# x turned by token tile, sums of squares on ScalarE, modulation products with the weights held, rows normalised in pairs of feature blocks

**Profile.** How to read it: one execution, slowest core, us unless ns; L and a number is a source line. 1 busy time by engine, 2 the same in 40 slices (tenths; PEclk the granted TensorE clock), 3 DMA queues, 4 the chain that set the end, 5 groups by cost and what they waited for, 6 DMA issues and landing times.

```text
span 2070.2 us, 28559 instructions
## 1 busy us (share of the span) xinstructions
PE 1985.3 (96%) x11631; PEld 1887.0 (91%) x11631; DVE 769.0 (37%) x1326; ACT 465.9 (23%) x670; POOL 188.3 (9%) x267
## 2 busy tenths in 40 slices
PE   7699999999999999999999977999999999999997
PEld 3499999999999997777999977999999999999997
DVE  2632221222333333223634446423432442343246
ACT  2333221222433432222202112111111111111113
POOL 3401006401000002120000003000000000000000
PEclk9799999999999999999999988999999999999999
DMA  8535334452343246453622220111111111111112
GB/s 255 188 121 163 124 122 132 146 154 66 99 129 103 88 132 164 133 190 108 221 84 84 85 61 21 41 51 41 41 51 41 41 50 41 41 41 51 41 51 87
DMA packets 225074, 200.84 MB, mean 97 GB/s; under 512 B 13155, under 2 KB 202391, under 8 KB 225007
## 3 DMA queue, kind: packets, MB, share of 16 engines
q1 hardware_dynamic: 215886, 166.31, 26.9%
q10 hardware_dynamic: 7721, 29.25, 3.6%
q0 software_dynamic: 1408, 4.46, 0.7%
HBM read 150.19 MB, written 49.92 MB: 97 GB/s over the span
## 4 chain that ended last, share of the span: by engine, by line
PE 93%; DVE 4%; ACT 1%; issue 1%; DMA 1%; DVEq 0%; ACTq 0%; SPq 0%
PE dense L1706 79%; PE misc L1992 2%; PE misc L1979 1%; PE misc L1795 1%; PE misc L1918 1%; PE misc L1922 1%; PE misc L1891 1%; DVE stage L1187 1%; PE misc L1920 1%; PE misc L1820 1%; PE misc L1819 1%; DVE stage L1188 1%; PE misc L1901 1%; DVE act_lo L1194 1%; PE misc L2091 0%
## 5 line engine op out<-in xcount | busy, mean ns | idle before, releaser
L1706 PE MATMUL dense<-act_hi,w_hi 128*128 128x384 f32 (+1 forms) x2808 | 647.1, 338 | 27.1 <-DVE act_lo L1194 24.4
L1706 PE MATMUL dense<-act_lo,w_hi 128*128 128x384 f32 (+1 forms) x2808 | 622.8, 330 | 0.0
L1706 PE MATMUL dense<-act_hi,w_lo 128*128 128x384 f32 (+1 forms) x2808 | 622.3, 330 | 0.0
L1706 PEld LDWEIGHTS dense<-act_hi,w_hi 128*128 128x128 f32 x2808 | 482.4, 189 | 51.4 <-issue 34.5
L1706 PEld LDWEIGHTS dense<-act_hi,w_lo 128*128 128x128 f32 x2808 | 483.7, 189 | 0.0
L1706 PEld LDWEIGHTS dense<-act_lo,w_hi 128*128 128x128 f32 x2808 | 482.3, 189 | 0.0
L1179 DVE TENSOR_TENSOR w_lo<-raw,w_hi 128x1024 fp32r<-128x1024 f32 x139 | 176.7, 1272 | 469.9 <-ACT w_hi L813 469.1
L813 ACT ACTIVATE w_hi<-raw 128x1024 fp32r<-128x1024 f32 x139 | 147.0, 1058 | 396.0 <-PE dense L1706 395.6
L1638 DVE SCALAR_TENSOR_TENSOR hmT<-dense,mod,hmT 128x768 f32<-128x768 f32 x80 | 81.4, 1018 | 69.0 <-PE dense L1706 68.5
L905 ACT ACTIVATE stage<-dense 128x768 f32<-128x768 f32 x52 | 42.2, 811 | 285.3 <-PE dense L1706 285.2
L1706 PE MATMUL dense<-a_lo,w_hi 128*128 128x384 f32 (+1 forms) x480 | 106.3, 329 | 0.0
(11 more groups left out here) (295 smaller groups left out, 1550.3 us busy)
## 6 DMA issues: line engine op xcount, KB each, us to landing
z_scratch<-stage ACTq DMA_DIRECT2D x52, 544.0 KB, 2.7
raw<-in_w_in_dram SPq DMA_DIRECT2D x53, 512.0 KB, 3.8
ada_w<-in_w_ada_dram SPq DMA_DIRECT2D x24, 1024.0 KB, 5.2
raw<-in_w_gate_up_dram SPq DMA_DIRECT2D x44, 512.0 KB, 3.7
stage<-z_scratch SPq DMA_DIRECT2D x24, 544.0 KB, 3.6
raw<-in_w_down_dram SPq DMA_DIRECT2D x22, 512.0 KB, 3.5
qkv<-z_scratch SPq DMA_DIRECT2D x8, 1024.0 KB, 6.9
cs<-in_state_mlstm_c_dram SPq DMA_DIRECT2D x32, 256.0 KB, 5.1
```

Source lines behind the costliest of these rows:

```text
L1706: ins = pe.matmul(tile(k, c), w[:, n % 2, off:off + P], x[:, xr, t0:t1], start=(first and p == 0), stop=(last and p == 2))
```

**Old kernel.**

| | before |
|---|---|
| time, median of 3 | 2071.3 us (2070.91 to 2072.18) |
| profiled execution: time, span | 2071.99 us, 2070.2 us |
| TensorE products busy | 1985.3 us (96%) |
| VectorE, ScalarE, GpSimd busy | 769.0, 465.9, 188.3 us |
| chain that ended last | TensorE 93%, of it the dense passes of L1706 79% |

**Computes.**

```python
def rmsnorm(x, g):
    xf = x.astype(jnp.float32)
    y = xf * lax.rsqrt(jnp.mean(xf * xf, axis=-1, keepdims=True) + EPS)
    return (y * g.astype(jnp.float32)).astype(x.dtype)
...
    mod = (jax.nn.silu(c) @ w_ada + b_ada)[:, None, :]
    sh1, sc1, gt1, sh2, sc2, gt2 = jnp.split(mod, 6, axis=-1)
    h = rmsnorm(x, g_mix) * (1 + sc1) + sh1
    z = h @ w_in
```

**Change tried.** x is loaded and turned by tiles of 128 tokens, eight transpositions a tile, into three pairs of PSUM banks, and VectorE copies each tile to `xT` in one instruction. ScalarE squares each tile with tokens on partitions and accumulates the row sums in the same instruction; the GpSimd work is gone. In the ten early modulation steps the piece of `w_ada` is now the stationary operand and `c` moves (nine columns), so that the result comes out turned; VectorE adds the bias. Their order puts shift and scale of the same feature blocks side by side, the buffer ring has three slots, and the last two steps run between the dense passes of `two_units`. The rows are normalised, scaled and split on VectorE and ScalarE by pairs of feature blocks, the first pairs before the last modulation steps are done.

```diff
+ADA_EARLY = (0, 4, 1, 5, 2, 6, 3, 7, 8, 9)
+ADA_FIRST = KT
+X_RING, ADA_RING = 3, 3
...
@@ -148,10 +143,11 @@
 
         early = ExitStack()
         xtok = sb(early, "xtok", [P, TT, D])
-        xn = xtok[:, :, :].rearrange("p j d -> p (j d)")[:, 0:KT * T].rearrange("p (k t) -> p k t", t=T)
         xT = sb(early, "xT", [P, KT, T])
-        xsq = sb(early, "xsq", [P, 2, T])
-        xssq = sb(early, "xssq", [P, T])
+        ada_w2 = sb(early, "ada_w2", [P, KT, 256])
+        rstdb = sb(early, "rstdb", [P, T])
+        xsum = sb(early, "xsum", [P, TT])
+        sb(early, "to_ada_w", [P, 112])
         ada_w = sb(early, "ada_w", [P, 2, KT, 256])
         cT = sb(early, "cT", [P, KT, GRP])
         vrow = sb(early, "vrow", [NV, P])
@@ -169,7 +165,8 @@
         h32 = stage
         cc, csig = stage[0:GRP, 0, 0:D], stage[0:GRP, 1, 0:D]
 
-        mod_rows = negg_s[0:GRP, :, :].rearrange("p h t -> p (h t)")
+        ada_slots = (ada_w[:, 0, :, :], ada_w[:, 1, :, :], ada_w2[:, :, :])
+        diag1 = xtok[:, 0:2, :].rearrange("p j d -> p (j d)")[:, 0:T]
 
         mixer = ExitStack()
         ext_p = sb(mixer, "ext_p", [P, PG, HIST + SEQ])
...
@@ -357,6 +357,10 @@
         def bank(r, n=512, rows=P):
             return misc[0:rows, r % 2, 0:n]
 
+        def x_banks(j):
+            b = 2 * (j % X_RING)
+            return dense[:, b:b + 2, :].rearrange("p b (k t) -> p (b k) t", t=P)
+
         def smp3(ap):
             return ap.rearrange("p (b t) -> p b t", t=NT)
 
...
                              ).then_inc(ada_in[a % 2], 16)
 
-            def ada_load(a, i=0, per=0):
-
-                wait_free(sp, ada_free, a, i, per)
-                sp.dma_start(ada_w[:, a % 2, :, :], w_cols(w_ada[0], i * (256 * per) + 256 * a, 256)
-                             ).then_inc(ada_in[a % 2], 16)
-
-            xp = x_prompt[0].rearrange("(j p) d -> p j d", p=P)
-            sp.dma_start(xtok[:, 0:8, 0:512], xp[:, :, 0:512]).then_inc(x_in[0], 16)
+            def ada_load(e):
+
+                if e >= ADA_RING:
+                    wait_full(sp, round_full, R_ADA + e - ADA_RING)
+                sp.dma_start(ada_slots[e % ADA_RING], w_cols(w_ada[0], 256 * ADA_EARLY[e], 256)
+                             ).then_inc(eada_in[e % ADA_RING], 16)
+
+            def x_load(j):
+                src = x_prompt[0, P * j:P * j + P] if j < 8 else x_sample.rearrange("b t d -> (b t) d")
+                sp.dma_start(xtok[0:P if j < 8 else SMP, j, :], src).then_inc(x_in[j], 16)
+
             for r, v in vecs:
                 n = v.shape[0] // P
                 sp.dma_start(vrow[r:r + n, :], v.rearrange("(k p) -> k p", p=P)).then_inc(small_in, 16)
-            sp.dma_start(xtok[0:SMP, 8, :], x_sample.rearrange("b t d -> (b t) d")).then_inc(x_in[2], 16)
+            for j in range(4):
+                x_load(j)
             ada_load(0)
-            sp.dma_start(xtok[:, 0:8, 512:1024], xp[:, :, 512:1024]).then_inc(x_in[1], 16)
-            for a in range(1, ADA0 // 2):
-                ada_load(a)
-                if a in (5, 6):
-                    load(a - 5, w_cols(w_in[0], GATE_COL if a == 5 else 0))
-            late_ada_load(0)
+            for j in range(4, TT):
+                x_load(j)
+            for e in range(1, ADA_FIRST):
+                ada_load(e)
+                if e in (3, 4):
+                    load(e - 3, w_cols(w_in[0], GATE_COL if e == 3 else 0))
+            sp.wait_ge(xt_free, TT)
+            sp.dma_start(z[Z_X:Z_X + KT].rearrange("k p t -> p k t"), xT[:, :, :]).then_inc(x_spilled, 16)
+            for e in range(ADA_FIRST, len(ADA_EARLY)):
+                ada_load(e)
             for j in range(2):
                 load(2 + j, w_cols(w_in[0], P * (1 + j)))
-
-            for s in range(2):
-                sp.wait_ge(tile_free[s], KT // 2)
-            sp.dma_start(z[Z_X:Z_X + KT].rearrange("k p t -> p k t"), xT[:, :, :]).then_inc(x_spilled, 16)
-
+            late_ada_load(0)
             late_ada_load(1)
 
             sp.wait_ge(gates_ready, 2)
...
@@ -670,18 +678,6 @@
                                base=0, pattern=[[-1, P]], channel_multiplier=1).then_inc(consts_ready, 1)
 
 
-            for k in range(KT):
-                pool.wait_ge(xsq_ready, k + 1)
-                if k == 0:
-                    pool.tensor_copy(xssq[:, :], xsq[:, 0, :]).then_inc(ssq_ready, 1)
-                else:
-                    pool.wait_ge(ssq_ready, k)
-                    pool.tensor_tensor(xssq[:, :], xssq[:, :], xsq[:, k % 2, :], ALU.add).then_inc(ssq_ready, 1)
-            wait_full(pool, tile_free, T_SS)
-            for k in range(KT):
-                pool.tensor_tensor(xn[:, k, :], xT[:, k, :], xssq[:, :], ALU.mult).then_inc(xn_ready, 1)
-
-
             pool.wait_ge(h_ready, KT)
             pool.wait_ge(x_spilled, 16)
             pool.memset(zeros[:, :], 0.0).then_inc(consts_ready, 1)
...
@@ -836,47 +832,34 @@
             act.wait_ge(c_in, 2 * 16)
             act.activation(csig, cc, ACT.Sigmoid).then_inc(csig_ready, 1)
 
-            def squares(k):
-                wait_full(act, tile_full, k)
-                if k >= 2:
-                    act.wait_ge(ssq_ready, k - 1)
-                copy2(k, xsq[:, k % 2, :], ACT.Square).then_inc(xsq_ready, 1)
-
-            def h_high(k):
-                act.wait_ge(h32_ready, k + 1)
-                act.activation(act_hi[:, k, :], h32[:, k % 2, :], ACT.Copy).then_inc(hhi_ready, 1)
-
-            squares(0)
-            squares(1)
+            for j in range(TT):
+                rows = P if j < 8 else SMP
+                act.wait_ge(x_in[j], 16)
+                if j:
+                    act.wait_ge(xsq_ready, j)
+                act.activation(rstdb[0:rows, 0:D], xtok[0:rows, j, :], ACT.Square, accum_out=xsum[0:rows, j:j + 1]
+                               ).then_inc(xsq_ready, 1)
             act.wait_ge(consts_ready, 3)
-            for a in range(ADA0 // 2):
-                r0, r1 = ada_rounds(a)
-                wait_full(act, round_full, r0)
-                act.sem_inc(ada_free[a % 2], 1)
-                if a == 0:
-                    act.wait_ge(silu_ready, 1)
-                act.activation(mod_rows, bank(r0, 256, GRP), ACT.Copy).then_inc(round_free[r0 % 2], 1)
-                if a + 2 < KT:
-                    squares(a + 2)
-                if a == 0:
-                    wait_full(act, round_free, R_VEC)
-                wait_full(act, round_full, r1)
-                for m in (2 * a, 2 * a + 1):
-                    ins = act.activation(mod[:, m, :], bank(r1, 2 * GRP)[:, GRP * (m % 2):GRP * (m % 2) + GRP],
-                                         ACT.Identity, bias=vec[:, V_ADA + m:V_ADA + m + 1])
-                ins.then_inc(round_free[r1 % 2], 1)
-                if a == A_NORM - 2:
-                    col_std(R_SS)
-                if a == A_NORM - 1:
-
-                    wait_full(act, tile_full, T_SS)
-                    copy2(T_SS, xssq[:, :]).then_inc(tile_free[T_SS % 2], 1)
+            act.wait_ge(rcol_ready, 1)
+            act.wait_ge(xsq_ready, TT)
+            act.activation(rcol[:, 0:8], xsum[:, 0:8], ACT.Sqrt, scale=1.0 / D, bias=epsc[:, 0:1]).then_inc(std_ready, 1)
+            act.activation(rcol[0:SMP, 8:9], xsum[0:SMP, 8:9], ACT.Sqrt, scale=1.0 / D, bias=epsc[0:SMP, 0:1]
+                           ).then_inc(std_ready, 1)
+            wait_full(act, tile_full, T_SS)
+            act.activation(wide(rstdb[:, :]), tile_wide(T_SS), ACT.Copy).then_inc(rstd_ready, 1)
+            act.activation(rstdb[:, 768:T], tile(T_SS, 2), ACT.Copy).then_inc(rstd_ready, 1)
+            act.wait_ge(rstd_ready, 2)
+            act.sem_inc(tile_free[T_SS % 2], 1)
+            for p in range(KT // 2):
+                act.wait_ge(hs32_ready, 3 * p + 3)
+                act.activation(act_hi[:, 2 * p:2 * p + 2, SEQ:T], stage[:, :, SEQ:T], ACT.Copy).then_inc(hhi_ready, 1)
+                for k in (2 * p, 2 * p + 1):
+                    act.wait_ge(h32_ready, k + 1)
+                    act.activation(act_hi[:, k, 0:SEQ], stage[:, k % 2, 0:SEQ], ACT.Identity, bias=mod[:, SH1 + k, 0:1]
+                                   ).then_inc(hhi_ready, 1)
+                if p == 1:
                     split_hi(0)
                     split_hi(1)
-                if a == A_NORM:
-                    h_high(0)
-            for k in range(1, KT):
-                h_high(k)
 
             act.wait_ge(h_ready, KT)
             wait_full(act, round_free, R_CT)
...
-                dve.wait_ge(xsq_ready, k + 1)
-                dve.tensor_copy(wide(xT[:, k, :]), tile_wide(k))
-                dve.tensor_copy(xT[:, k, 768:T], tile(k, 2)).then_inc(tile_free[k % 2], 1)
-
-            link(dve.memset(rcol[:, :], 0.0))
-            take_x(0)
-            take_x(1)
+            def take_x(j):
+
+                n = P if j < 8 else SMP
+                dve.wait_ge(xt_full, j + 1)
```

(217 more changed lines are left out.)

**Forecast.** TensorE, nearly always busy after the double unit, was to make kernel time follow that unit's end: 4 us earlier at low clock, 25 or more at full clock; leaning to low clock, 8 us was taken. Predicted 2063 us, range 2045 to 2072.

**Effect.** The edit hardly moved the run time (-0.3%).

| | before | after |
|---|---|---|
| median | 2071.3 us (2067.56 to 2073.27, 11 runs) | 2065.89 us (2060.58 to 2068.73, 11 runs) |
| ratio | | 0.997, 95% interval 0.9962 to 0.9978 |
| first dense product | 93.45 us | 74.04 us (77.88 us in a second trace) |
| end of the double unit | 119.76 us | 110.77 us (115.92 us) |
| from there to the end of the span | 1950.4 us | 1948.0 us (1948.2 us) |

The kernel is 5.4 us faster. Dense work starts 16 to 19 us earlier. The double unit behind it (`two_units`, the first two dense weight blocks) takes 37 to 38 us instead of 26.3, as it now holds the last two modulation steps and more passes at the low clock, and gives much of that back. The first trace is of the shortest run, 2060.58 us; the second is of a run of 2065.8 us, near the median.

What follows compares the result with a forecast made beforehand.

Steps and rivals of the forecast that it cites:

- low-clock case: Modulation steps with held weights at clock 0.50: 6.8 us each, dense work from 76 us, double unit ending near 116; 70%.
- full-clock case: Modulation steps at full clock, 3.4 us each plus waits for VectorE: dense work near 57 us, end 25 us or more earlier.
- 22.4 us of GpSimd work: Before the first dense product: GpSimd normalisation of eight rows, leaving TensorE nearly idle, removed; VectorE takes over in pairs.
- Small waits 1 us: Before the dense work, low-clock sum: small waits add 1 us.
- The eight steps: Modulation steps ahead of the dense work: about 52 us together at the low clock.
- the first step: First modulation step, at the start of the kernel: starts near 13 us.
- the broadcast of the reciprocal roots: Before the dense work, low-clock sum: the broadcast takes 2 us.
- Double unit: First two dense weight blocks: 39.8 us instead of 26.3, taking in the last two modulation steps, ending near 116 us.
- The two late steps: Last two modulation steps, inside the double unit: 4.3 us each, as they begin at full clock.
- The slowed dense passes: Dense work behind the late steps, inside the double unit: about 3.4 us for being slowed.
- A stall of 1.5 us for the last load: End of the double unit: the late modulation load costs about 1.5 us.
- The slower outcome: Clock 0.50 through both late steps and well into the dense passes: some 12 us more, about 2079 us; slower 0.08.

**Why the prediction was right, and where its terms were off.**

- **Main cause, forecast as the likelier case and shown.** The kernel is only 5.4 us faster because the new order gains about 14 us at the start, and the modulation products with held weights, as written, lose 8 to 9 of these again at the low clock. With the old form of the products put back alone, the kernel after took 2055.6 us, where the kernel before took 2069.7 in the same session. The prediction said, at 70%, that these products, with nine moving columns, would run at the low clock, 6.8 us a step. The four steps ahead of the dense work took 6.86 us each at a granted clock of 0.50. With the same weight loads and 108 moving columns instead of nine, the kernel took 2049.6 us in that session, 20.1 us less than the kernel before. Put alone into the kernel before, the held weights cost 28 us (2097.75 against 2069.73 us in the same session).
- **Busy share and clock.** In the kernel before with the held weights alone, TensorE was busy in each of 30 us and the clock stayed at 0.50. The Trainium skill's page "TensorE: Matmul & The Clock Gate", section "What's actually happening", says that a monitor sets the clock by how busy TensorE has been recently. Read as the busy share of the profile, that does not fit this stretch, and the measurement decides.
- **The time.** The prediction had a low-clock case with dense work from 76 us and the end of the double unit (the first two dense weight blocks) at 116 us, 4 us earlier than before, so near 2067 us. It mixed this with a full-clock case into 2063 us. The measured median is 2065.9 us; a trace of a run near the median has 77.9 and 115.9 us. So the low-clock case gave the right end of the double unit, and the weight given to the full-clock case made the forecast 4 us too low against it. The rest of the kernel was 2.3 to 2.4 us shorter in the traces than before, and so the median lies 3 us above the forecast and not 4.
- **Where the gain comes from.** The prediction named the 22.4 us of GpSimd work that kept TensorE idle. With only that multiplication put back on GpSimd the kernel after took 2082.2 us, about 18 us more: TensorE waited 21.2 us for VectorE, which needed 18 us for the first pair instead of 7. The Trainium skill's page "SBUF — State Buffer", section "Who interferes with whom", describes a port pair shared by the two engines and held for a whole instruction. This case's rows agree: 2.56 us for an instruction that takes 0.28 us alone. The other parts of the new order (x by token tiles, the sums of squares on ScalarE) were not timed alone.
- **Missed term: the waits.** "Small waits 1 us" was 4.9 us. TensorE stands still while VectorE works off the first pair, because the PSUM bank that the next step writes is freed only behind it, and that pair took 7.0 us (39.5 to 46.5) where about 6 was counted.
- **The other terms up to the dense work, in part luck.** The eight steps were set at 52 us and took 47.7 us in the trace near the median (4.38 + 12.08 + 3.76 + 27.44), as the first ones ran partly at full clock. Against this stand the waits, 3.9 us more, the first step, set near 13 us, which began at 15.1, and the broadcast of the reciprocal roots, set at 2 us, which took 3.9 at the low clock. These errors largely cancel, and so a start at 77.9 us came near the 76 of the sum.
- **Double unit.** Forecast 39.8 us, measured 36.7 and 38.0. The two late steps were set at 4.3 us each and took 3.7 and 4.1 in the second trace. The slowed dense passes, set at 3.4 us, come to 3.9 (38.0 - 26.3 - 7.8). A stall of 1.5 us for the last load did not come: the next product starts as the double unit ends. Here, too, the sum is nearer than its terms: that its end, 116 us, and the measured 115.9 agree so closely is luck.
- **Full-clock case, wrong in size.** It was to start dense work near 57 us and gain 25 us or more. With 108 moving columns dense work started at 65.3 us, and the kernel gained 20 us. VectorE's pairs take over as the limit (waits of 5.0 and 2.0 us), and behind each wait the clock is low again for a while: 0.50 in all of 45 to 50 us.
- **The slower outcome.** The prediction's way to 2079 us needed the low clock to last through both late steps and far into the dense passes. The late steps ran at full clock but for their last microsecond or less, and the dense passes were back at it some 3 to 6 us later.
- **Still open.** The double unit's end explains 3.8 to 9.0 us of gain in the two traces; the rest of the kernel was 2.4 and 2.3 us shorter there than in the one trace of before. In the four changed kernels it lay between 1949.0 and 1950.3 us, so this is not put down to the change.

**What to carry to other kernels.**

Here a product that holds large weights and moves nine columns cost its weight loads, and left TensorE at the low clock for itself and for the passes behind it: compare both forms at the clock they would be granted, and read the granted clock beside the busy share, which stood at 100% here at half the speed. Repeating the few columns in the moving operand cost no new buffer and made the kernel 14 to 15 us faster (20.1 us under the kernel before, against 5.4 and 5.8). When a phase on TensorE is shortened, look which engine feeds its buffers next; with 108 moving columns the wait for VectorE's first pair cost 5.0 us, and the steps behind it began at the low clock.

**What had not been expected of the hardware.**

- More work was faster: the product of 128 held columns with 108 moving ones took 3.7 us for 32 passes at full clock, about what nine moving columns take there (3.63 us), while nine took 6.86 us in steady state, at the low clock.
- TensorE at 100% busy for 30 us on end stayed at a granted clock of 0.50 (held weights, nine moving columns), and even nine transpositions of 128 columns between two steps (2.25 us at the low clock) did not lift it.
- The same kernel spread over 8 us (2060.58 to 2068.73), and over 7 us in the second session. Two traces of it put a difference of 5.15 us ahead of the double unit's end, with 58 and 68 us at the low clock, and 0.2 us behind it.
